# Router products on the raw stream in a two-layer decoder kernel

## The chip, the cores and the metric

The kernel runs on all 8 cores of one Trainium2 chip. Each core computes 2048 of the 16384 output positions (2 sequences of 8192) and a halo of 130 positions ahead of them; no core waits for another. The metric is the time on the device, in microseconds, of the slowest core.

## The reference, cut to what matters

Sixteen learned positions are put ahead of each sequence, and two layers follow, with D = 1024.

```python
h = h + short_conv_mixer(rms_norm(h, g0), ...)            # layer 0
h = h + hierarchical_moe(rms_norm(h, g1), ...)
k, v = shared_kv(h, ...)                                  # layer 1
h = h + sliding_window_attention(rms_norm(h, g3), ..., k, v)
h = h + hierarchical_moe(rms_norm(h, g4), ...)
out = rms_norm(h, g5)[:, 16:]

def rms_norm(x, g):   # x * rsqrt(mean(x*x) + eps) * g
def hierarchical_moe(t):
    g_logits = t @ rg_w + rg_b                            # 4 groups, the best one is taken
    e_logits = t @ re_w + re_b                            # 8 experts in it, the best two
    top_w = softmax(top_v) * softmax(g_logits)[best]
    out = sum over the two of (silu(t @ w_gate[e]) * (t @ w_up[e]) * top_w) @ w_down[e]
```

There are 32 experts, each with D -> 256 -> D. The 36 logits of a token (4 of groups, 32 of experts) are a float32 product of its normalised row with a [1024, 36] matrix, so that the choice of experts is that of the reference.

## The kernel before, in words

The stream h lies in SBUF, transposed and in float32: h[:, c, t] holds channel 128c+p of position t. The program has five stages, with a barrier of all engines behind each of the first four.

**Convolution stage** (phase_conv). Nine tiles, one of 130 positions and eight of 256. For a tile, TensorE computes eight products J_pe (24 matmuls each, L679); ScalarE copies two of their three parts out of PSUM (gcs, gbs), VectorE multiplies and applies the taps (L805, L789, L817), and four output products WOUT_pe (L691) are added to h by VectorE (L828). The order is written out by hand: every engine runs a loop over steps k, one product J per step and eight steps per tile, and in each step its pieces of other tiles, at fixed offsets (OUT_AT, ROUTE_AT). Semaphores keep the engines apart by some two steps. The input tile's own norm (XN_dve, L778) is computed three steps ahead of its products.

**Routing** is attached to each tile, from step ROUTE_AT[d] on, with offsets i in the table STAGE. In the convolution stage: i=0 ScalarE squares the tile (L294); i=1 TensorE sums over the channels with a matrix of ones (L298), and ScalarE makes rstd by Ln and Exp (L303, L305); i=2 and 3 VectorE writes the normalised tile in float32, x32, in eight operations (L434); i=3 and 4 ScalarE casts it to bf16, xnb (L350); i=5 TensorE computes the logits from x32 (L386; a float32 matmul is two instructions in the trace, so 32 for a tile of 256); i=6 VectorE adds the bias and chooses the group (L440 to L450); i=7 and 8 it takes the two best experts (L455 to L465), and TensorE transposes xnb into rows (L411), which ScalarE copies out (L366); i=10 TensorE counts the tokens ahead of each one that go to the same expert (L401, L404), VectorE adds them to the running counts cnt (L469, L471); i=11 GpSimd works out the slots in ten operations (L501 to L510) and VectorE the weights (slotw); i=12 VectorE writes the slot numbers (L483, L484), and GpSimd sends the rows to them by indirect DMA (L163). In the attention stage the offsets are those of the second entry of STAGE, and x32 is a part of arena that this stage also uses for K, V and Q (XH_pool, L1256, XQ_pool, L1264, XH_act, L1491).

**Between the stages.** After the last tile's slots, overflow_dve computes tables of the tokens above 160 per expert on VectorE (L545 to L567), which the gathers of the expert stage need, and then zeroes arena[3] (L569), one of two buffers for weights of overflow units; the other, wov, is zeroed in moe_dve (L1131).

**Expert stages** (phase_moe). For each expert, weights are loaded from HBM (L583, L589), and rows are turned, multiplied and written back. Some overflow units of 128 rows stand between them, with gathered weights (L921). GpSimd issues these loads in program order.

**Attention stage** (phase_stream). The same kind of loop, eight steps per tile. Expert outputs of layer 0 are gathered and added to h (L1600, L1411, L1594), K, V and Q are computed (L1350, L1361) and rotated (L1535 on VectorE, L1243 and L1245 on GpSimd), scores and values follow (L1376, L1390), with a mask applied by VectorE (L1546, L1549), and four output products per tile (L1401) are added to h (L1567) at steps 28, 29, 32 and 33 behind the tile's start. Meanwhile GpSimd copies weights of the next expert stage to bf16 in HBM (L578).

The router's matrix wr and bias rb are loaded by SyncE's queue at the start of the stage (L637, L638 and L1308, L1309), and signal rw0 or rw1.

## Time and profile before

| | us |
|---|---|
| median of 3 runs | 1776.75 |
| lowest, highest | 1771.78, 1777.12 |
| profiled execution, its own time | 1793.17 |
| its span, slowest core (3) | 1792.0 |
| busy: TensorE, VectorE, ScalarE, GpSimd | 1281.2, 850.9, 744.9, 718.9 |
| stages by core 3's timeline: convolution | 0 to 427 |
| first experts | 427 to 808 |
| attention | 808 to 1341 |
| second experts | 1341 to 1690 |
| final norm | 1690 to 1792 |

All profile times below are of core 3, from the start of its span. The profiled execution is longer than the median of the runs, so that a sum of its durations is scaled before it is compared with them. Busy shares are averages over stages with different limits.

### The profile page before, as it was taken

How to read it: one execution, taken by the hardware profiler on the slowest of the kernel's cores; microseconds unless marked ns; L12 is line 12 of the kernel's file. 1: busy time of each engine (PE TensorE's matmuls, PEld its weight loads, DVE VectorE, ACT ScalarE, POOL GpSimd, SP SyncE). 2: the span in 40 equal slices, each digit the busy share in tenths (PEclk: the TensorE clock that was granted, in tenths of full speed). 3: DMA queues.
4: the chain of work that ended last, by engine and by line, in shares of the span. 5: the costliest groups of instructions: out<-in, count | busy, mean ns of one | idle time of the engine just before them, and what ended most of it. 6: DMA issues, size and time to landing. Idle time of an engine off the chain costs nothing.

```text
span 1792.0 us, 33939 instructions; the slowest of 8 cores (1748.6 to 1792.0 us)
## 1 busy us (share of the span) xinstructions
PE 1281.2 (71%) x11490; PEld 989.8 (55%) x11490; DVE 850.9 (47%) x1947; ACT 744.9 (42%) x1197; POOL 718.9 (40%) x889
## 2 busy tenths in 40 slices
PE   3998999864667776871567886778736787788553
PEld 2787788753555564651334555555534566666442
DVE  2567567655222222221357778777552222222277
ACT  2454344432333333332367766666412333333253
POOL 2011432234323223223687667654242233232377
PEclk9899899967888888895678888888758899998855
DMA  9998998963999899779878544435446799999695
GB/s 164 236 141 189 166 128 132 176 120 89 199 224 217 207 221 205 183 212 197 159 139 150 119 112 104 85 75 106 123 154 165 206 247 242 245 252 242 188 314 191
DMA packets 99756, 314.59 MB, mean 176 GB/s; under 512 B 35779, under 2 KB 46403, under 8 KB 89172
## 3 DMA queue, kind: packets, MB, share of 16 engines
q0 software_dynamic: 54336, 178.10, 56.0%
q1 hardware_dynamic: 45252, 134.33, 21.9%
q8 instruction: 96, 1.57, 0.4%
q14 instruction: 72, 0.59, 0.1%
HBM read 566.13 MB, written 163.58 MB: 407 GB/s over the span
## 4 chain that ended last, share of the span: by engine, by line
PE 37%; DMA 25%; DVE 14%; issue 10%; POOL 8%; ACT 4%; DVEq 1%; another core or an unknown queue 0%; POOLq 0%; ACTq 0%; SPq 0%
DMA sb_wov<-wcat,sb_o_rw 11%; PE psb L1008 9%; PE psb L679 6%; DMA sb_arena<-wcat 5%; PE psb L1031 5%; DMA sb_arena<-wcat,sb_o_rw 5%; PE psb L386 4%; PE psb L1350 4%; PE psb L691 2%; PE psb L971 2%; DMA sb_arena<-w_in 2%; PE psb L298 2%; PE psb L1401 1%; POOL sb_y L159 1%; DMA sb_y<-ys,sb_slot 1%
## 5 line engine op out<-in xcount | busy, mean ns | idle before, releaser
L1116 DVE TENSOR_TENSOR sb_hd<-psb,sb_sil 128x256 bf16<-128x256 f32 (+1 forms) x128 | 58.6, 458 | 493.1 <-PE psb L1008 443.7
L1008 PE MATMUL psb<-sb_xT,sb_arena 128*128 128x160 bf16 x2048 | 176.7, 252 | 66.8 <-DMA sb_arena<-wcat 63.8
L679 PE MATMUL psb<-sb_xnA,sb_arena 128*128 128x256 bf16 (+1 forms) x1728 | 206.4, 282 | 20.7 <-DVE sb_xnA L778 12.1
L1008 PEld LDWEIGHTS psb<-sb_xT,sb_arena 128*128 128x128 bf16 x2048 | 164.2, 107 | 92.6 <-issue 91.7
L679 PEld LDWEIGHTS psb<-sb_xnA,sb_arena 128*128 128x128 bf16 x1728 | 171.0, 105 | 46.2 <-issue 22.6
L1031 PE MATMUL psb<-sb_arena,sb_hd 128*128 128x512 bf16 (+1 forms) x640 | 163.2, 385 | 0.6 <-ACT sb_yo L1078 0.3
L1074 ACT ACTIVATE sb_yh<-psb 32x1024 f32<-32x1024 f32 x64 | 64.8, 1012 | 169.2 <-PE psb L1031 166.5
L1064 ACT ACTIVATE sb_sil<-psb 128x256 f32<-128x256 f32 (+1 forms) x128 | 52.7, 412 | 181.3 <-PE psb L1008 171.6
L1055 ACT ACTIVATE sb_xT<-psb 128x1024 bf16<-128x1024 bf16 x64 | 65.6, 1024 | 143.7 <-PE psb L971 137.7
L159 POOL DMA_INDIRECT sb_xo<-xs,sb_o_rx x64 | 65.8, 1028 | 142.9 <-PE psb L971 115.8
L1008 PE MATMUL psb<-sb_xU,sb_wov 128*128 128x128 bf16 x1024 | 74.9, 241 | 64.4 <-DMA sb_wov<-wcat,sb_o_rw 64.3
L1008 PEld LDWEIGHTS psb<-sb_xU,sb_wov 128*128 128x128 bf16 x1024 | 70.3, 109 | 76.9 <-issue 74.2
L163 POOL DMA_INDIRECT xs<-sb_xr,sb_slot x66 | 70.3, 1065 | 87.1 <-DVE sb_slot L484 44.5
L159 POOL DMA_INDIRECT sb_wov<-wcat,sb_o_rw x32 | 32.1, 1002 | 163.0 <-PE psb L1031 146.2
L578 POOL DMA_DIRECT2D wb<-wcat x99 | 53.3, 546 | 99.2 <-PE psb L679 99.0
L159 POOL DMA_INDIRECT sb_arena<-wcat,sb_o_rw x32 | 32.1, 1002 | 151.2 <-PE psb L1031 131.6
L1031 PEld LDWEIGHTS psb<-sb_arena,sb_hd 128*128 128x128 bf16 (+1 forms) x640 | 54.1, 99 | 68.6 <-issue 31.8
L163 POOL DMA_INDIRECT ys<-sb_yo,sb_o_rx x64 | 64.7, 1012 | 66.5 <-ACT sb_yo L1078 36.8
L1008 PE MATMUL psb<-sb_xU,sb_arena 128*128 128x128 bf16 x1024 | 68.5, 230 | 32.0 <-DMA sb_arena<-wcat,sb_o_rw 31.8
L159 POOL DMA_INDIRECT sb_y<-ys,sb_slot x66 | 72.1, 1093 | 43.0 <-PE psb L1411 22.3
L1008 PEld LDWEIGHTS psb<-sb_xU,sb_arena 128*128 128x128 bf16 x1024 | 64.9, 104 | 42.3 <-issue 37.5
L1350 PE MATMUL psb<-sb_xq,sb_arena 128*128 128x256 bf16 x512 | 71.7, 301 | 22.8 <-DVE sb_rp L1535 9.7
(209 smaller groups left out, 2920.2 us busy)
## 6 DMA issues: line engine op xcount, KB each, us to landing
wb<-wcat POOLq DMA_DIRECT2D x99, 512.0 KB, 10.6
sb_arena<-wb SPq DMA_DIRECT2D x33, 1536.0 KB
sb_arena<-wcat POOLq DMA_DIRECT2D x31, 1536.0 KB
ys<-sb_ym SPq DMA_DIRECT2D x64, 512.0 KB
sb_xg<-xs SPq DMA_DIRECT2D x64, 256.0 KB
xs<-sb_zrow SPq DMA_DIRECT2D x1, 10240.0 KB, 121.0
sb_h<-xT POOLq DMA_DIRECT2D x8, 1024.0 KB, 34.0
ys<-sb_yh SPq DMA_DIRECT2D x64, 128.0 KB
```

The source lines that it names most:

```text
L159: return nc.gpsimd.indirect_dma_start(out=out, out_offset=None, in_=src, in_offset=bass.IndirectOffsetOnAxis(ap=idx, axis=0), bounds_check ...
L163: return nc.gpsimd.indirect_dma_start(out=dst, out_offset=bass.IndirectOffsetOnAxis(ap=idx, axis=0), in_=src, in_offset=None, bounds_check ...
L386: mm = nc.tensor.matmul(ps[:, 3584 + 64 * b:3584 + 64 * b + 36], lhsT=B["x32"][:, c, 128 * b:128 * b + 128], rhs=B["wr"][:, c, :], start=( ...
L578: nc.gpsimd.dma_start(out=dst, in_=src).then_inc(S("cp%d%d" % (l, i % 4)), 16)
L679: mm = nc.tensor.matmul(ph(bank, half, n), lhsT=wcol(j, c, part), rhs=xn[ti % 2][:, c, :n], start=(c == 0), stop=(c == NCH - 1))
L1008: mm = nc.tensor.matmul(ps[:, bank * 512 + f * n:bank * 512 + (f + 1) * n], lhsT=w_[:, col:col + 128], rhs=x_[:, c, 0:n], start=(c == 0), ...
L1031: mm = nc.tensor.matmul(ps[0:b - a, (bank + half) * 512:(bank + half + 1) * 512], lhsT=hd[G % 2][:, f, a:b], rhs=w_[:, col:col + 512], sta ...
L1055: nc.scalar.activation(out=xT[gm(l, i) % 5][:, :, 0:128], in_=ps[:, (n % 2) * 512:(n % 2) * 512 + 512].bitcast(BF16).rearrange("p (c x) -> ...
L1064: nc.scalar.activation(out=sil[G % 2][:, :, 0:n], in_=ps[:, 1024:1024 + 2 * n].rearrange("p (f x) -> p f x", f=2), func=AF.Silu).then_inc( ...
L1074: nc.scalar.activation(out=yh[g % 2][:], in_=ps[0:T2, 3072:4096], func=AF.Copy).then_inc(S("y67"), 1)
L1116: nc.vector.tensor_tensor(out=hd[G % 2][:, :, 0:n], in0=ps[:, 1536:1536 + 2 * n].rearrange("p (f x) -> p f x", f=2), in1=sil[G % 2][:, :, ...
L1350: mm = nc.tensor.matmul(ph(4, half, n), lhsT=w3[:, c, col + half * 128:col + half * 128 + 128], rhs=x_[:, c, :n], start=(c == 0), stop=(c ...
```

## The change

- The router's products read h itself. route_gain multiplies the gain of the norm into wr, once per layer, on VectorE ahead of the stage's other work, when rw0 or rw1 shows both loads. rstd is applied to the logits instead: TensorE turns the row rstd into a column per token (a product of one row with a one, signal rtok), VectorE copies it from PSUM (rt) and computes logits * rt + bias, one operation per block of 128 tokens.
- x32 is gone. VectorE's eight normalising operations write xnb in bf16; ScalarE's two casts per tile are gone, and so are the waits between XH_pool and the routing. The logits lie at another place in PSUM (LOGITS).
- The offsets in STAGE are shorter: the rows are sent at i=9 instead of 12, and at i=7 instead of 10. The `elif`s become `if`s, since two pieces can share an offset.
- In the last tile of each layer the slots are computed by VectorE, in eight operations (slots_dve), right behind its counts.
- In the attention stage the last tile's output products stand at steps 28 to 31, and its routing starts two steps earlier (ROUTE_FROM).
- The zeroing of arena[3] moves from overflow_dve to moe_dve, behind XT_dve(0).

```diff
-        STAGE = [dict(route=5, lg=6, top=7, rows=7, dvx=9, place=10, slots=11, send=12, bank=6),
-                 dict(route=4, lg=5, top=6, rows=6, dvx=8, place=8, slots=9, send=10, bank=7)]
+        STAGE = [dict(route=2, lg=3, top=4, rows=5, dvx=6, place=7, slots=8, send=9, bank=6),
+                 dict(route=0, lg=2, top=3, rows=3, dvx=5, place=5, slots=6, send=7, bank=7)]
...
-            elif i in (3, 4):
-                c = 4 * i - 12
-                act.wait_ge(S("rowsT"), b0)
-                act.wait_ge(S("x32"), 8 * D_ + c + 4)
-                nc.scalar.activation(out=B["xnb"][:, c:c + 4, :n], in_=B["x32"][:, c:c + 4, :n], func=AF.Copy).then_inc(S("xnb"), 1)
...
+            if i == g["route"]:
                 pe.wait_ge(S("cnt"), D_)
-                pe.wait_ge(S("lnR"), D_ + 1)
-                pe.wait_ge(S("rw%d" % l), 32)
+                pe.wait_ge(S("rg"), l + 1)
+                pe.wait_ge(S(("hadd", "oadd")[l]), 4 * d + 4)
                 for b in range(nb):
                     for c in range(NCH):
-                        pe.wait_ge(S("x32"), 8 * D_ + c + 1)
-                        mm = nc.tensor.matmul(ps[:, 3584 + 64 * b:3584 + 64 * b + 36], lhsT=B["x32"][:, c, 128 * b:128 * b + 128], rhs=B["wr"][:, c, :],
+                        mm = nc.tensor.matmul(ps[:, LOGITS + 64 * b:LOGITS + 64 * b + 36], lhsT=h[:, c, t0 + 128 * b:t0 + 128 * b + 128], rhs=B["wr"][:, c, :],
                                               start=(c == 0), stop=(c == NCH - 1))
                 mm.then_inc(S("logits"), 1)
+            if i == 2:
+                pe.wait_ge(S("rsR"), D_ + 1)
+                for b in range(nb):
+                    mm = nc.tensor.matmul(ps[:, LOGITS + 128 + b:LOGITS + 129 + b], lhsT=B["rstd"][0:1, 128 * b:128 * b + 128], rhs=c_one32[0:1, 0:1],
+                                          start=True, stop=True)
+                mm.then_inc(S("rtok"), 1)
...
+        def route_gain(l, B):
+            dve.wait_ge(S("rw%d" % l), 32)
+            nc.vector.tensor_tensor(out=B["wr"][:], in0=B["wr"][:], in1=gains[:, (1, 4)[l], :].unsqueeze(2).to_broadcast([128, NCH, 36]),
+                                    op=ALU.mult).then_inc(S("rg"), 1)
...
+                dve.wait_ge(S("rowsT"), blk_id(l, d))
                 for c in range(4 * i - 8, 4 * i - 4):
-                    nc.vector.scalar_tensor_tensor(out=B["x32"][:, c, :n], in0=h[:, c, t0:t0 + n], scalar=gains[:, gi, c:c + 1],
-                                                   in1=B["rstd"][:, :n], op0=ALU.mult, op1=ALU.mult).then_inc(S("x32"), 1)
+                    mm = nc.vector.scalar_tensor_tensor(out=B["xnb"][:, c, :n], in0=h[:, c, t0:t0 + n], scalar=gains[:, (1, 4)[l], c:c + 1],
+                                                        in1=B["rstd"][:, :n], op0=ALU.mult, op1=ALU.mult)
+                mm.then_inc(S("xnb"), 1)
+            if i == g["lg"]:
                 gl, el = B["lg"][:, 0:nb, 0:4], B["lg"][:, 0:nb, 4:36]
+                dve.wait_ge(S("rtok"), D_ + 1)
+                nc.vector.tensor_copy(out=T("rt"), in_=ps[:, LOGITS + 128:LOGITS + 128 + nb].unsqueeze(2)).then_inc(S("rt"), 1)
+                dve.wait_ge(S("rt"), D_ + 1)
                 dve.wait_ge(S("logits"), D_ + 1)
...
+                for b in range(nb):
+                    mm = nc.vector.scalar_tensor_tensor(out=B["lg"][:, b, :], in0=ps[:, LOGITS + 64 * b:LOGITS + 64 * b + 36], scalar=B["rt"][:, b, :],
+                                                        in1=B["rb"][:], op0=ALU.mult, op1=ALU.add)
+                mm.then_inc(S("lg"), 1)
...
+                if d == len(TILES[l]) - 1:
+                    slots_dve(l, d, B)
...
-            if i == STAGE[l]["slots"]:
+            if i == STAGE[l]["slots"] and d < len(TILES[l]) - 1:
...
-            dve.wait_ge(S("table"), 3 * l + 1)
-            nc.vector.memset(arena[:, 3, :].bitcast(F32), 0.0).then_inc(S("table"), 1)
...
                 def conv_dve():
                     dve.wait_ge(S("cw"), 16)
+                    route_gain(0, B)
                     nc.vector.memset(zrow[:], 0.0).then_inc(S("zrow"), 1)
...
                 def moe_dve():
                     XT_dve(0)
+                    dve.wait_ge(S("table"), 3 * l + 1)
+                    nc.vector.memset(arena[:, 3, :].bitcast(F32), 0.0).then_inc(S("table"), 1)
...
+                ROUTE_FROM = [8 * (d + 1) + 34 for d in range(NT - 2)] + [8 * (NT - 1) + 32]
+                STEPS = ROUTE_FROM[-1] + 9
...
-                OUT = (28, 29, 32, 33)
+                OUT = [(28, 29, 32, 33)] * (NT - 1) + [(28, 29, 30, 31)]
...
-                    if ti >= 5:
-                        pool.wait_ge(S("logits"), tile_id(1, ti - 5) + 1)
-                        pool.wait_ge(S("xnb"), 2 * tile_id(1, ti - 5) + 2)
...
                 def stream_dve():
+                    route_gain(1, B)
                     dve.wait_ge(S("tab"), 16)
```

slots_dve computes the same numbers as GpSimd's ten operations; where one of its eight needs the result of another, it waits for it on the semaphore rv:

```diff
+        def slots_dve(l, d, B):
...
+            nc.vector.tensor_tensor(out=T("tt"), in0=T("pos"), in1=row(c_turn), op=ALU.mult).then_inc(S("rv"), 1)
+            nc.vector.scalar_tensor_tensor(out=T("val"), in0=T("pos"), scalar=128.0, in1=row(c_rest), op0=ALU.is_ge, op1=ALU.mult).then_inc(S("rv"), 1)
+            nc.vector.tensor_tensor(out=t2, in0=T("pos"), in1=row(c_base), op=ALU.add).then_inc(S("rv"), 1)
+            dve.wait_ge(S("rv"), at + 1)
+            nc.vector.tensor_tensor(out=T("tt"), in0=T("tt"), in1=row(c_delta), op=ALU.add).then_inc(S("rv"), 1)
...
```

## Rows read from the trace of the kernel before

**Rows 1.** Busy time by stretch: PE, PEld, DVE, ACT, POOL (instructions); PE clock, DMA share, GB/s.
```profile
42.40:120.00 77.60, 73.12 (x704) 64.10 (x705) 43.66 (x120) 35.82 (x103) 7.18 (x12) 0.92 1.02 190
...
1000.00:1240.00 240.00, 185.67 (x1341) 126.80 (x1338) 188.30 (x426) 155.91 (x222) 147.57 (x186) 0.85 0.51 107
```
**Rows 2.** The tile sb_rb: its two loads (durations ns, first and last start us), time to landing.
```profile
L638 SPq DMA_DIRECT2D sb_rb<-rb x1: 595/595/595, 3.4 to 3.4; - x1
L1309 SPq DMA_DIRECT2D sb_rb<-rb x1: 577/577/577, 810.9 to 810.9; - x1
...
DMA to landing us min/median/max: 9.8/24.8/39.8
```
**Rows 3.** Timeline, start of two stages: start, us, engine, line, what [idle before <-releaser].
```profile
14.08 2.21 DVE L778 SCALAR_TENSOR_TENSOR sb_xnA<-sb_h,sb_gains_sb,sb_rstdA 128x130 bf16<-128x130 f32 x8 [3.02 <-ACT sb_rstdA L305]
...
16.44 2.76 PE L679 MATMUL psb<-sb_xnA,sb_arena 128*128 128x130 bf16 x24 [3.33 <-DVE sb_xnA L778]
...
36.12 1.65 PE L679 MATMUL psb<-sb_xnA,sb_arena 128*128 128x130 bf16 x24 [2.00 <-DMA sb_arena<-w_in]
...
38.88 3.25 DVE L778 SCALAR_TENSOR_TENSOR sb_xnA<-sb_h,sb_gains_sb,sb_rstdA 128x256 bf16<-128x256 f32 x8
42.39 23.85 PE L679 MATMUL psb<-sb_xnA,sb_arena 128*128 128x256 bf16 x240 [4.62 <-DVE sb_xnA L778]
...
826.63 0.76 DVE L1573 COPY sb_tab<-sb_mask 128x1024 bf16<-128x1024 bf16 x2 [24.50 <-DMA sb_mask<-mask]
```
**Rows 4.** Timeline, one turn of the convolution loop.
```profile
264.12 3.66 PE L386 MATMUL psb<-sb_wr,sb_xn 128*128 128x36 f32 x32
...
282.85 1.89 ACT L294 ACTIVATE sb_sqR<-sb_h 128x2048 bf16<-128x2048 f32 x1
...
284.89 1.03 PE L298 MATMUL psb<-sb_sqR,sb_onesb 128*128 128x256 bf16 x8 [2.24 <-ACT sb_sqR L294]
```
**Rows 5.** Timeline, tail of the convolution stage.
```profile
352.44 2.78 PE L679 MATMUL psb<-sb_xnA,sb_arena 128*128 128x256 bf16 x24
...
379.27 0.69 DVE L828 TENSOR_TENSOR sb_h<-psb,sb_h 128x512 f32<-128x512 f32 x1 [0.17 <-DVE sb_r_em L450]
...
388.77 5.41 PE L386 MATMUL psb<-sb_wr,sb_xn 128*128 128x36 f32 x24 [0.99 <-DVE sb_xn L434]
...
394.29 0.23 DVE L440 TENSOR_TENSOR sb_r_lg<-psb,sb_rb 128x72 f32<-128x72 f32 x1 [3.31 <-PE psb L386]
...
401.37 0.19 DVE L471 TENSOR_TENSOR sb_cnt<-psb,sb_cnt 128x32 f32<-128x32 f32 x1
...
406.55 0.29 DVE L483 TENSOR_REDUCE sb_r_sf<-sb_r_pick 128x4 f32<-128x128 f32 x1 [3.78 <-POOL sb_r_pick L510]
...
423.00 2.62 DVE L569 MEMSET sb_arena<- 128x3072 f32 x1 [0.78 <-DVE sb_o_rw L567]
```
**Rows 6.** Lines L448 and L1600 (durations ns min/median/max), then the timeline of one attention turn.
```profile
L448 DVE TENSOR_TENSOR sb_r_gm<-sb_r_gm,sb_r_tm x17: 163/168/5251, 125.1 to 1310.4; 128x8 f32<-128x8 f32 x16, 128x4 f32<-128x4 f32 x1
...
L1600 DVE SCALAR_TENSOR_TENSOR sb_y<-sb_y,sb_slotw x17: 1270/1471/5039, 832.2 to 1149.2; 128x1024 f32<-128x1024 f32 x17
...
1129.90 4.86 DVE L448 TENSOR_TENSOR sb_r_gm<-sb_r_gm,sb_r_tm 128x8 f32<-128x8 f32 x1
...
1130.24 4.30 POOL L1256 TENSOR_TENSOR sb_arena<-sb_h,sb_rstdK 128x1024 f32<-128x1024 f32 x2
...
1137.74 0.59 PE L1390 MATMUL psb<-sb_PT,sb_Vp 128*128 128x512 bf16 x1 [7.28 <-DVE sb_PT L1549]
```
**Rows 7.** Timeline, tail of the attention stage.
```profile
1292.05 0.69 DVE L1567 TENSOR_TENSOR sb_h<-psb,sb_h 128x512 f32<-128x512 f32 x1 [0.39 <-PE psb L1401]
...
1301.75 7.01 PE L386 MATMUL psb<-sb_wr,sb_arena 128*128 128x36 f32 x32 [3.10 <-DVE sb_arena L434]
...
1308.88 0.23 DVE L440 TENSOR_TENSOR sb_r_lg<-psb,sb_rb 128x72 f32<-128x72 f32 x1 [4.50 <-PE psb L386]
```
**Rows 8.** Timeline, start of the second expert stage.
```profile
1364.12 3.57 PE L1008 MATMUL psb<-sb_xU,sb_wov 128*128 128x128 bf16 x32 [12.91 <-DMA sb_wov<-wcat,sb_o_rw]
```

More of the change, by code:

```diff
@@ L315, in dispatch_buffers @@
             B["rb"] = sb(stack, "rb", [128, 36], F32)
-            B["x32"] = x32
             B["xnb"] = sb(stack, "xnb", [128, NCH, TW], BF16)
@@ L331, in build_program @@
         nrv = [0]
+        LOGITS = 3840
         def dispatch_act(l, d, i, B):
@@ L343, in dispatch_act @@
             elif i == 1:
-                act.wait_ge(S("x32"), 8 * D_)
+                act.wait_ge(S("xnb"), 2 * D_)
+                act.wait_ge(S("rt"), D_)
                 RS_act("R", D_, B["rstd"], g["bank"], n)
-            elif i in (3, 4):
-                c = 4 * i - 12
-                act.wait_ge(S("rowsT"), b0)
-                act.wait_ge(S("x32"), 8 * D_ + c + 4)
-                nc.scalar.activation(out=B["xnb"][:, c:c + 4, :n], in_=B["x32"][:, c:c + 4, :n], func=AF.Copy).then_inc(S("xnb"), 1)
-            elif i == g["top"]:
+            if i == g["top"]:
                 act.wait_ge(S("gsh"), D_ + 1)
@@ L394, in dispatch_pe @@
                 rows_pe(l, d, 1, B)
-            elif i == g["place"]:
+            if i == g["place"]:
                 pe.wait_ge(S("xr"), b0 + nb)
@@ L451, in dispatch_dve @@
                                           in1=T("gm").unsqueeze(3).to_broadcast([128, nb, 4, 8]), op=ALU.add))
-            elif i - g["top"] in (0, 1):
+            if i - g["top"] in (0, 1):
                 s_, v_ = (("sel1", "v1"), ("sel2", "v2"))[i - g["top"]]
@@ L465, in dispatch_dve @@
                     nc.vector.tensor_tensor(out=T("dv"), in0=T("v2"), in1=T("v1"), op=ALU.subtract).then_inc(S("dv"), 1)
-            elif i == g["place"]:
+            if i == g["place"]:
                 dve.wait_ge(S("place"), D_ + 1)
@@ L484, in dispatch_dve @@
                 nc.vector.tensor_copy(out=slot[l][:, blk0:blk0 + nb, :], in_=B["sf"][:, 0:nb, :]).then_inc(S("slot"), 1)
+        def slots_dve(l, d, B):
+            nb = TILES[l][d][1] // 128
+            T = lambda k: B[k][:, 0:nb, :]
+            row = lambda ap: ap.unsqueeze(1).to_broadcast([128, nb, 32])
+            at = nrv[0]
+            nrv[0] += 7
+            t2 = B["pick"][:, 0:nb, 1, :]
+            dve.wait_ge(S("slot"), tile_id(l, d))
+            nc.vector.tensor_tensor(out=T("tt"), in0=T("pos"), in1=row(c_turn), op=ALU.mult).then_inc(S("rv"), 1)
[3 more added lines that the diff above has]
+            nc.vector.tensor_tensor(out=T("tt"), in0=T("tt"), in1=row(c_delta), op=ALU.add).then_inc(S("rv"), 1)
+            dve.wait_ge(S("rv"), at + 3)
+            nc.vector.tensor_tensor(out=T("val"), in0=T("val"), in1=t2, op=ALU.add).then_inc(S("rv"), 1)
+            dve.wait_ge(S("rv"), at + 4)
+            nc.vector.scalar_tensor_tensor(out=T("tt"), in0=T("pos"), scalar=float(CAP), in1=T("tt"), op0=ALU.is_ge, op1=ALU.mult).then_inc(S("rv"), 1)
+            dve.wait_ge(S("rv"), at + 6)
+            nc.vector.tensor_tensor(out=T("val"), in0=T("val"), in1=T("tt"), op=ALU.add).then_inc(S("rv"), 1)
+            dve.wait_ge(S("rv"), at + 7)
+            nc.vector.tensor_tensor(out=B["pick"][:, 0:nb, :, :], in0=B["sel"][:, 0:nb, :, :],
+                                    in1=T("val").unsqueeze(2).to_broadcast([128, nb, 2, 32]), op=ALU.mult).then_inc(S("pick"), 1)
         nrp = [0]
@@ L1182, in phase_stream @@
                 rden = [sb(st, "rden%d" % i, [64, 512], F32) for i in range(2)]
-                B = dispatch_buffers(st, 1, x32)
-                STEPS = 8 * (NT - 1) + 34 + 11
+                B = dispatch_buffers(st, 1)
+                ROUTE_FROM = [8 * (d + 1) + 34 for d in range(NT - 2)] + [8 * (NT - 1) + 32]
+                STEPS = ROUTE_FROM[-1] + 9
                 blks = [t0 + b0 for (t0, n) in tiles for b0 in range(0, n, 128)]
@@ L1437, in stream_pe @@
                         for o in range(4):
-                            for ti in tiles_at(k, OUT[o], 1):
-                                OPROJ_pe(ti, o)
+                            for ti in range(1, NT):
+                                if k == 8 * ti + OUT[ti][o]:
+                                    OPROJ_pe(ti, o)
                         for hf in (1, 0):
@@ L1584, in stream_dve @@
                         for o in range(4):
-                            for ti in tiles_at(k, OUT[o], 1):
-                                oadd_dve(ti, o)
+                            for ti in range(1, NT):
+                                if k == 8 * ti + OUT[ti][o]:
+                                    oadd_dve(ti, o)
                         for hf in (1, 0):
```

33 lines of the change are left out of this document (11 added, 22 removed).

## The prediction

> **What bounds the kernel now.** I read the page first (busy shares by 40 slices, then the chain that ended last), then busy time by stage, then the timeline at the start, in one turn of each loop and at both tails, each time asking which wait ends last. The program is five stages in a row, with a barrier behind each. The convolution stage (0 to 427 us) is bound by TensorE: after the first 42.4 us it is busy 73.12 of 77.6 us [rows 1]. Its last 30 us, and those of the attention stage, are a serial chain that routes one last tile, through VectorE, TensorE and GpSimd in turn. The two expert stages wait for weight transfers, one of them 12.91 us [rows 8], but they begin when that chain ends, so a tail that is shorter moves everything behind it. The attention stage is bound by no single engine: TensorE 185.67 and VectorE 188.30 of 240 us [rows 1].
>
> **Start of the convolution stage.** route_gain is put ahead of everything in conv_dve, and it waits for both router loads (rw0 at 32). They are late: the bias was issued at 3.4 and landed 39.8 us later, at 43.2 (of its two loads this is the slow one [rows 2]). Before, VectorE asked for them only at the first logits, behind 120 us, so this was hidden. Now its wait holds the zeroing of zrow and u and the first normalised tile XN_dve(0), queued behind it on VectorE, and TensorE waits for that. XN_dve(0) started at 14.08 [rows 3]. It now starts at 43.2 plus about 0.45 for the multiply (128x288, an estimate from the 0.42 of 128x256 two-operand work) and about 1 for the two memsets: 44.7. The first products start 2.4 later as before (14.08 to 16.44), at 47.1. Then come the four products of tile 0, two at 2.7 and two at 1.65 (the two levels in [rows 3]), some 3 for tile 1's squares and sums between them, 1.1 to VectorE's XN of tile 1 (37.8 to 38.9), and 3.5 for that until TensorE starts (38.88 to 42.39): 47.1 + 5.4 + 3.3 + 3 + 1.1 + 3.5 = 63.4, of which about 1 overlaps. That is 62 against 42.39: **20 us later**. It isn't 29, since the weight transfers that TensorE waited for in between have landed. Bounds: 17 with all products at 1.65, 22 with all at 2.7. Behind 42.4 TensorE had 4.5 idle us in 77.6, so nothing absorbs it. In the attention stage the same wait is covered: issued at 810.9 and landed 9.8 later, 820.7, while VectorE's first operation there waited for the mask until 826.63 [rows 2, 3].
>
> **The convolution loop.** Taken off: 34 casts to bf16 on ScalarE, which wait for nobody's sake but their own. The two times four normalising operations stay on VectorE, with bf16 out. Added per tile: four instructions on TensorE for rtok, at 0.11 each as the router's 32 took 3.66 [rows 4], 0.44 us; on VectorE the copy rt with its wait and one operation more for the logits, 0.5 us. The stage's own slack decides the rest. TensorE lost 2.24 us per tile before the norm sum, because the square on ScalarE started at 282.85, behind a tap that waited for VectorE, which was in the chain of the top-2 [rows 4]. The new order moves that chain from steps 5 to 7 of the eight to steps 2 to 4, where it meets the four bf16 writes (step 2: about 1.5 of products, 1.7, and 2.7 of logits and group choice, 5.8 us in a step of 3.5). ScalarE at stage 4 now waits for transposes that TensorE issues one step later, and the copies gcs and gbs of the next product are queued behind that wait. My estimates for steps 0 to 7, from the durations in one turn of the timeline, are for VectorE 2.0, 3.1, 5.8, 4.0, 5.2, 3.3, 3.7, 2.4 (29.5 us) and for TensorE 3.5, 6.6, 3.5, 4.4, 4.8, 4.8, 4.5, 2.6 (34.7). Laid against each other, VectorE, held for 1.6 by gcs in step 4, ends step 6 about 36 us from the turn's start, when product 7 is done at 34.7; the square starts 1 us later, so that TensorE again waits about 2 us at the norm sum, and VectorE has caught up in the next step 0. The other small waits go. I take 0.3 us per tile less, **-2 us**, with -8 to +16 as bounds (the whole 2.24 saved in four tiles; 2 us more in each of eight).
>
> **Tail of the convolution stage.** T0 = 355.2, when the last product ends [rows 5]. Before: logits of the last tile at T0+39.1, counts at T0+46.4. Now tile 7's routing products and its em are done earlier and no longer stand between the output products: h of the last tile is ready near T0+19.3 instead of T0+24.8 [rows 5], 5.5 less. The square, the norm sum (1.9 each) and Ln/Exp (1.0) follow, then the router's products, which need no rstd any more but stand behind the norm sum on TensorE: 7.0 at the slow level (24 of 32 took 5.41 [rows 5]). Then rtok and rt about 1. Sum: logits at T0+32, **-7.3**. Slots: GpSimd's ten operations stood between the counts at 401.6 and VectorE's next at 406.55, 5.0 us [rows 5]. VectorE does eight, at a pitch of 0.33 where one waits for the other, 2.3, but the 1.1 of slotw, which ran beside GpSimd, now stands ahead of send: **-1.6**. The memset of arena[3], 2.62 and 0.4 around it, leaves the path: XT_dve(0) follows the table directly, **-3.0**. It is covered: GpSimd issues five gathers of rows (6.5 us) before it asks for that memset. Sum -12, bounds -14 and -9.
>
> **The attention loop.** With x32 gone from the shared buffer, ScalarE is freed of two casts per tile and of the waits ahead of them. In four tiles the operation L448, with a median of 0.168, took up to 5.25 us, in one 4.86: it started just ahead of GpSimd's 4.30 us of XH and ended with it. TensorE then stood 7.28 us, until L1549 [rows 6]. The logit chain moves from step 7 to step 4, away from XH. If that stall went for good, 4.7 us per tile would go. But what is queued behind it is L1549 and L1600, which also read two operands from SBUF, and L1600, with a median of 1.47, itself took up to 5.04 [rows 6]. The Trainium skill (SBUF — State Buffer, "Who interferes with whom") says that a VectorE instruction with two SBUF inputs and a GpSimd instruction that reads SBUF exclude each other for a whole instruction; by that rule, the stall moves to the next such operation. Besides, GpSimd's slots and scatters (10 us) move from behind XQ to ahead of its second half. Followed through the turn from 1128: VectorE comes to L1600 without its logit chain and is held there until 1134.5, 3.5 us earlier than it was done with the stall and the rest of the chain (1138.0); with the top-2 gone from the next steps it is 6 us early at K's rotation. GpSimd, with slots and scatters ahead of it, ends the second half of XQ near 1156, though, 1.5 us later than before, and the logit chain now stands in step 4 between two rotations. What is left is 1.2 us per tile in four tiles: **-5 us**, bounds -20 and +8.
>
> **Tail of the attention stage.** The last tile's output products stand in four steps in a row, and tile 6's chain is two to three stages shorter: the last oadd, at 1292.05 before, comes some 4.5 us earlier. From there to the logits it took 16.8 (1292.05 to 1308.88), with 7.01 for the router's products and a send in between [rows 7]. Now these products stand ahead of the norm sum: 0.9 + 3.5 to 7.0 + 1.9 + 1.1 + 0.8 + 0.3, so 8.5 to 12; I take 11.8, 5 less: -9.5 in all. Slots -1.6 and memset -3.0 as above: **-14**, bounds -17 and -10. The first overflow unit of the second expert stage waited for its gather, issued behind the memset of wov, and that comes 3 us earlier with the rest, its 12.91 us of waiting with it [rows 8].
>
> **Sum** in the profiled execution (1793.17 us; span 1792.0): +20 - 2 - 12 - 5 - 14 = -13, 1780. That execution is 0.9% above the median of 1776.75, so I scale: **1764 us**. Own range 1753 to 1775.
>
> **Rivals.** Crowded loop (slower): in the convolution stage VectorE or ScalarE lets TensorE wait in steps 4 to 7, 2 to 3.5 us per tile, 16 to 28 us. From 1.6 us per tile on, the whole gain is gone; at 22 us in place of -2 it ends at 1787. For it: VectorE's idle time in the loop is small and all work is in order; against it: products may run about two steps ahead.
> No wait at the start: the bias lands before it is asked for. 33 us less, 1744. Against it: the 39.8 us are measured, and TensorE needs XN.
> The attention loop is freed for good (the stall is gone, ScalarE no longer held): 15 more off, 1749. For it: 7.28 us of TensorE's idle time per tile; against it, L1600.
> The expert stages wait for transfers anyway: the memsets are worth nothing, -7 in all, 1770.
>
> **Chances.** Forecast 0.43; crowded loop 0.25; no wait 0.07; freed loop 0.12; experts hide it 0.13. What this measurement can tell from no change is 0.3%, 5 us. Faster 0.37 + 0.07 + 0.12 + 0.07 = 0.63; same 0.04 + 0.06 + 0.06 = 0.16; slower 0.02 + 0.19 = 0.21. The range, 1745 to 1788, leaves out 1 in 10 on either side.
>
> **What would show it.** Start: sb_xnA's first operation near 45 and VectorE idle there on the DMA of rb. Loop: tile pitch 37.5 and the idle time before the norm sum. Tails: logits of the last tile 7 and 9.5 us closer to the last product. L448 at 0.17, and L1600 or L1549 above 3. I am wrong if the pitch exceeds 39, or if the first XN starts before 30.

## The result: slower by 1.6%, and the profile after

The kernel after the change takes 1801.24 us (median of 5 runs, 1799.47 to 1842.11) against 1775.31 us before (5 runs beside it). The ratio is 1.0157, with a 95% interval of 1.0118 to 1.0196. The forecast was 1764, with a range up to 1788: wrong in sign, and outside the range. In some executions of any of these kernels the cores of one die, or of both, show a lower granted clock and take longer (1842.11 is one); every ratio with its interval leaves these executions out, the medians and the highest times do not.

Where the time went can be read by cutting each profiled execution at marks that all kernels share: first and last starts of the product lines. The table is the mean over the eight cores of one execution each; all numbers are first or last starts of lines, in us, and their differences. J is the convolution's product (L679 before, L712 after), "expert" the first L1008 or L1042, "output" L1401 or L1436.

```
stretch                                    before   after  change  predicted
start to tile 1's first product J            42.8    53.1   +10.3        +20
that to the last product J                  311.8   311.1    -0.7         -2
last J to the first expert product           72.0    63.9    -8.1        -12
first expert stage, to first output product 520.1   518.2    -1.9          0
first to last output product (attention)    333.6   361.0   +27.4         -5
last output to second expert stage           49.9    42.3    -7.6        -14
second expert stage and final stage         445.3   443.4    -1.9          0
whole                                      1775.5  1793.0   +17.5        -13
```

The page of the slowest core after says less than this table:

```profile
PE 1297.6 (72%) x11556; PEld 999.9 (55%) x11556; DVE 842.5 (46%) x1998; ACT 711.8 (39%) x1163; POOL 708.3 (39%) x869
```

ScalarE lost 33 us of work (744.9 on the page before) and TensorE gained 16 (1281.2), and neither tells where the 20 us between the slowest cores' spans (1792.0 and 1812.3) come from.

Every row for which a change was predicted, but one, went the predicted way; the attention loop alone turns -9.9 into +17.5. The first expert stage's row holds also the start of the attention stage.

The start on core 1, the slowest after (span 1812.3). Timeline, to be laid beside [rows 3]: start, us, engine, line, what, then the idle time before it and what ended it.

```profile
35.60 0.46 DVE L419 TENSOR_TENSOR sb_wr<-sb_wr,sb_gains_sb 128x288 f32<-128x288 f32 x1 [29.48 <-DMA sb_rb<-rb]
...
37.33 2.22 DVE L811 SCALAR_TENSOR_TENSOR sb_xnA<-sb_h,sb_gains_sb,sb_rstdA 128x130 bf16<-128x130 f32 x8 [0.17 <-DVE sb_u L829]
...
39.69 5.36 PE L712 MATMUL psb<-sb_xnA,sb_arena 128*128 128x130 bf16 x48 [26.99 <-DVE sb_xnA L811]
...
55.67 4.51 PE L712 MATMUL psb<-sb_xnA,sb_arena 128*128 128x256 bf16 x27 [5.25 <-DVE sb_xnA L811]
```

VectorE stands idle for 29.48 us on a bias of 18 KB, with the first normalised tile queued behind it: the wait that was predicted, and shorter.

The attention loop. What TensorE waited for on core 3 between 950 and 1340 us, first before, then after (us in total, times, longest):

```profile
PE psb L1390 <- DVE sb_PT L1549: 33.3, 8, 7.6
...
PE psb L401 <- DVE sb_r_selb L464: 7.5, 4, 2.3
PE psb L1350 <- POOL sb_xq L1264: 5.8, 4, 2.4
```

```profile
PE psb L414 <- DVE sb_xnb L439: 45.2, 8, 6.0
PE psb L1385 <- POOL sb_xq L1299: 16.0, 4, 5.6
...
PE psb L1425 <- DVE sb_PT L1585: 14.8, 5, 5.9
```

A new wait heads the list: the transposes of the routed rows (L414) wait for xnb (L439), once per tile, 5.6 us each, where before ScalarE had cast xnb two and three steps ahead of them. This is not the stall of VectorE behind GpSimd: the last four of the eight waits, 4.8 to 5.9 us, come after 1200 us, where no operation of VectorE is held up any more. One turn on core 1 shows how; VectorE and TensorE in order of time:

```profile
1069.71 1.66 DVE L439 SCALAR_TENSOR_TENSOR sb_xnb<-sb_h,sb_gains_sb,sb_rstdR 128x256 bf16<-128x256 f32 x4
1070.49 1.91 PE L1436 MATMUL psb<-sb_OT,sb_arena 128*128 128x256 bf16 x16
1071.29 0.15 DVE L445 COPY sb_r_den<-psb 128x2 f32<-128x2 f32 x1
...
1073.83 0.23 DVE L460 TENSOR_TENSOR sb_r_em<-sb_r_lg,sb_r_gm 128x64 f32<-128x64 f32 x1
1074.23 0.87 DVE L1595 TENSOR_TENSOR sb_OT<-psb,sb_rden 64x256 bf16<-64x256 f32 x2 [0.17 <-DVE sb_r_em L460]
1075.13 0.69 DVE L1582 TENSOR_TENSOR sb_PT<-sb_PT,sb_tab 128x1024 bf16<-128x1024 bf16 x1
1075.74 1.41 DVE L1571 TENSOR_TENSOR sb_rp<-psb,sb_cs 128x256 f32<-128x256 f32 x4
1077.07 0.68 DVE L1603 TENSOR_TENSOR sb_h<-psb,sb_h 128x512 f32<-128x512 f32 x1
1077.67 1.85 DVE L439 SCALAR_TENSOR_TENSOR sb_xnb<-sb_h,sb_gains_sb,sb_rstdR 128x256 bf16<-128x256 f32 x4
1079.66 1.01 PE L414 MATMUL psb<-sb_identb,sb_xnb 128*128 128x128 bf16 x8 [7.26 <-DVE sb_xnb L439]
```

VectorE is busy throughout: four bf16 writes (step 2), the logit chain (still step 2), then of step 3 OT, the mask on the scores (L1582), the rotation and oadd, and as the last work of step 3 the other four writes. TensorE's step 3 asks for them at its own end. It had finished its step's products at 1072.4 and had nothing else in order. I read the lists so that every engine of this stage then loses the lead that it had. In the same 240 us as in [rows 1] VectorE's busy time falls from 188.30 to 161.41, in part because less work gets done (TensorE's instructions fall from 1341 to 1266), at nearly the same granted clock (0.84, before 0.85):

```profile
1000.00:1240.00 240.00, 179.57 (x1266) 122.03 (x1267) 161.41 (x394) 137.79 (x200) 143.27 (x189) 0.84 0.44 96
```

### The profile page after: what moved, and what is told of

Its sections match the earlier page's. It is cut to its first block, busy times and chain, and to the rows that moved or that the text cites. A ratio compares the mean times of both kernels' runs of the same rounds, so it can differ in the third digit from the quotient of the medians.

```text
span 1812.3 us, 33939 instructions; the slowest of 8 cores (1774.1 to 1812.3 us)
## 1 busy us (share of the span) xinstructions
PE 1297.6 (72%) x11556; PEld 999.9 (55%) x11556; DVE 842.5 (46%) x1998; ACT 711.8 (39%) x1163; POOL 708.3 (39%) x869
## 4 chain that ended last, share of the span: by engine, by line
PE 43%; DMA 20%; DVE 13%; issue 9%; POOL 6%; ACT 4%; another core or an unknown queue 4%; DVEq 1%; SPq 0%; ACTq 0%; POOLq 0%
PE psb L1042 10%; DMA sb_wov<-wcat,sb_o_rw 9%; PE psb L712 9%; PE psb L1065 6%; DMA sb_arena<-wcat,sb_o_rw 5%; PE psb L1385 4%; PE psb L383 3%; PE psb L724 2%; PE psb L1005 2%; PE psb L1436 2%; DMA sb_rb<-rb 2%; DVE sb_xnb L439 2%; DVE sb_rp L1571 1%; PE psb L298 1%
## 5 line engine op out<-in xcount | busy, mean ns | idle before, releaser
L712 PE MATMUL psb<-sb_xnA,sb_arena 128*128 128x256 bf16 (+1 forms) x1728 | 200.2, 276 | 42.8 <-DVE sb_xnA L811 40.1
L1042 PE MATMUL psb<-sb_xT,sb_arena 128*128 128x160 bf16 x2048 | 174.1, 248 | 67.4 <-DMA sb_arena<-wcat 41.0
L1042 PEld LDWEIGHTS psb<-sb_xT,sb_arena 128*128 128x128 bf16 x2048 | 159.0, 105 | 95.8 <-issue 94.7
L712 PEld LDWEIGHTS psb<-sb_xnA,sb_arena 128*128 128x128 bf16 x1728 | 165.8, 102 | 66.7 <-issue 45.8
L1065 PE MATMUL psb<-sb_arena,sb_hd 128*128 128x512 bf16 (+1 forms) x640 | 167.0, 391 | 3.5 <-issue 2.7
L1042 PE MATMUL psb<-sb_xU,sb_wov 128*128 128x128 bf16 x1024 | 76.4, 244 | 42.9 <-DMA sb_wov<-wcat,sb_o_rw 30.1
L1042 PEld LDWEIGHTS psb<-sb_xU,sb_wov 128*128 128x128 bf16 x1024 | 72.1, 111 | 55.7 <-issue 53.1
L1385 PE MATMUL psb<-sb_xq,sb_arena 128*128 128x256 bf16 x512 | 76.3, 314 | 26.9 <-POOL sb_xq L1299 21.9
L1042 PE MATMUL psb<-sb_xU,sb_arena 128*128 128x128 bf16 x1024 | 70.8, 234 | 30.1 <-DMA sb_arena<-wcat,sb_o_rw 27.4
L1042 PEld LDWEIGHTS psb<-sb_xU,sb_arena 128*128 128x128 bf16 x1024 | 66.9, 106 | 41.0 <-issue 37.0
## 6 DMA issues: line engine op xcount, KB each, us to landing
sb_h<-xT POOLq DMA_DIRECT2D x8, 1024.0 KB, 31.5
```

The costliest lines, as they stand in the source:

```text
L712: mm = nc.tensor.matmul(ph(bank, half, n), lhsT=wcol(j, c, part), rhs=xn[ti % 2][:, c, :n], start=(c == 0), stop=(c == NCH - 1))
L1042: mm = nc.tensor.matmul(ps[:, bank * 512 + f * n:bank * 512 + (f + 1) * n], lhsT=w_[:, col:col + 128], rhs=x_[:, c, 0:n], start=(c == 0), ...
L1065: mm = nc.tensor.matmul(ps[0:b - a, (bank + half) * 512:(bank + half + 1) * 512], lhsT=hd[G % 2][:, f, a:b], rhs=w_[:, col:col + 512], sta ...
L1385: mm = nc.tensor.matmul(ph(4, half, n), lhsT=w3[:, c, col + half * 128:col + half * 128 + 128], rhs=x_[:, c, :n], start=(c == 0), stop=(c ...
```

## Experiments

All times are compared with the kernel before, run beside them on the same chip (medians 1777.3 to 1778.3). "Stretch" is the first to the last output product, the mean over eight cores of one execution.

**The start: a1_gain_late.** Edit to the kernel after:

```
                     dve.wait_ge(S("cw"), 16)
-                    route_gain(0, B)
...
                     for k in range(STEPS):
+                        if k == 8:
+                            route_gain(0, B)
```

> The multiplication of the router's weights by the gains (route_gain(0)) is moved from the head of VectorE's queue to step 8 of the convolution loop; all else as in the kernel after. Theory (the start is a real cost, as predicted, but the smaller one): the first products of tile 1 go back from a mean of 53.1 us to 42.8 as before, the first expert stage begins some 10 us earlier (428.1 to 418), and the time falls by 8 to 12 us, to about 1790, still slower than before by 0.5 to 1%. Rival (transfers of expert weights hide the start): the expert stage begins earlier but ends at the same time, and the time stays within 3 us of 1801. Rival (the start is the whole loss): 1775 or less.

Measured 1791.28 us, ratio 1.0067 (1.0041 to 1.0094). Tile 1's first product is at 40.4, the first expert product at 419.0 instead of 428.1. The start was a real cost of 10 us; it is neither hidden in the expert stages nor the main loss.

**TensorE's question, one step later: a2_rows_later.** Edit to the attention stage's steps alone (the start as in the kernel after):

```
-  dict(route=0, lg=2, top=3, rows=3, dvx=5, place=5, slots=6, send=7, bank=7)
+  dict(route=0, lg=2, top=4, rows=4, dvx=6, place=6, slots=7, send=8, bank=7)
```

> In the attention stage the transposes of the routed rows, the top-2, the placement, slots and sends all come one step later than in the kernel after (rows and top at step 4 in place of 3), so that TensorE asks for xnb a step after VectorE writes it. Theory (TensorE's wait of 5 to 7 us per tile for the second half of xnb is what makes the attention loop 27 us longer): that wait (45 us in eight tiles) nearly goes, the stretch from the first to the last output product falls from 361 us to 335 to 345, and the time is about 1780 (1775 to 1788). Rival (VectorE is simply behind in these steps, so TensorE waits for it at the next product of another kind, the masked scores or the rotation): the wait changes its name, the stretch stays above 355, the time within 5 us of 1801. Rival (GpSimd's late XQ is the cause): little, as XQ's waits of 16 us stay; up to -8 us as the sends now stand behind the first half of XQ only.

Measured 1776.62 us, ratio 0.9959 (0.9918 to 0.9999). The stretch is 321.3 us, 40 less than after and 12 less than before: more than was expected, and both rivals fell. The wait for xnb on core 3 is down to 8.1. A new one heads the list: the placement (L404) waits for the top-2. The timeline of core 1 shows what stands behind some of it:

```profile
PE psb L404 <- DVE sb_r_selb L474: 29.3, 6, 6.8
...
PE psb L1425 <- DVE sb_OT L1595: 13.9, 8, 3.9
...
PE psb L414 <- DVE sb_xnb L439: 8.1, 3, 5.3
```

```profile
1072.22 5.41 DVE L469 TENSOR_TENSOR sb_r_sel<-sb_r_sel,sb_r_tm 128x64 f32<-128x64 f32 x1
...
1072.46 2.18 POOL L1291 TENSOR_TENSOR sb_arena<-sb_h,sb_rstdK 128x1024 f32<-128x1024 f32 x1
...
1075.12 2.19 POOL L1291 TENSOR_TENSOR sb_arena<-sb_h,sb_rstdK 128x1024 f32<-128x1024 f32 x1
...
1077.73 0.23 DVE L474 TENSOR_TENSOR sb_r_selb<-sb_r_sel 128x64 bf16<-128x64 f32 x1
...
1078.11 0.19 PE L404 MATMUL psb<-sb_r_selb,sb_triu 128*128 128x32 bf16 x1 [6.93 <-DVE sb_r_selb L474]
```

An operation of 0.23 us took 5.41, ending 0.3 us after GpSimd's second half of XH. On core 3 three of the four long waits of L404 (6.0 to 6.8 us) follow such an operation; the fourth, of 5.9, does not.

**The same question, answered earlier: c4_xnb_early.** TensorE's order stays, VectorE's changes (start mended as in a1):

```
-            if i in (2, 3):
+            for hf in (((0,), (1,)) if l == 0 else ((0, 1), ()))[i - 2] if i in (2, 3) else ():
...
-                for c in range(4 * i - 8, 4 * i - 4):
+                for c in range(4 * hf, 4 * hf + 4):
```

> The kernel after with route_gain(0) at step 8, and VectorE writes both halves of xnb of the attention stage at step 2, ahead of the logit chain, in place of one at 2 and one behind the chain at 3. TensorE's order stays, with the rows at step 3. Theory (TensorE waits because it asks at step 3 for what VectorE writes last in its own step 3): the wait for xnb falls from 45 us to 10 to 20 (what is left is the wait for lg, since the rows share a bank with the logits), the stretch of the output products from 360 us to 335 to 345, the time from 1791 to 1768 to 1778. Rival (only a whole step more for TensorE helps): the wait goes over to lg whole, the time stays within 5 us of 1791.

Measured 1777.30 us, ratio 1.0000 (0.9962 to 1.0039); stretch 342.9, against 359.5 in a1. The wait at L414 goes from 45.2 to 7.3 and is one for the logits now. With a2 this shows the cause from both sides: whether TensorE asks later or VectorE answers earlier, most of the loss goes: 40 and 17 us of the stretch.

**GpSimd's sends: a3_send_later.** Only `slots=6, send=7` becomes `slots=8, send=9`.

> Only GpSimd's slots and scatters of the attention stage are moved, from steps 6 and 7 to steps 8 and 9, behind both halves of XQ as in the kernel before; TensorE's and VectorE's orders stay as in the kernel after. Theory (TensorE waits for xnb): the wait for xnb of 45 us stays; the waits for sb_xq (10 to 22 us in the stage) shrink to 5 to 8, worth 5 to 10 us: 1791 to 1796. Rival (GpSimd's delay of XQ is what makes VectorE late and so the xnb wait too): both waits go, and the time falls by 20 to 27 us to about 1777. Third: no change, 1801, as TensorE takes the wait elsewhere.

Measured 1805.31 us (4 runs, 1795.14 to 1813.15), ratio 1.0120 (1.0063 to 1.0176). The wait for xnb stays, and is even longer (core 3: 54.4 us in eight instead of 45.2; core 1: 56.1), and the waits for sb_xq are gone from the head of the list. The stretch is 351.3, 10 less than after, yet the time did not follow; on the time this run decides nothing, but it excludes the rival by which XQ was the cause of all.

**All three: a4_rows_send_gain** (start, rows one step later, slots and sends at 8 and 9).

> All three at once: route_gain at step 8 of the convolution loop, rows, top-2 and placement of the attention stage one step later, slots and sends behind XQ. Theory: the terms add, -10, -20 and -5: about 1765 (1758 to 1775), 0.5% faster than before, since both tails keep their gain of about 8 us each. Rival (waits only change places in the attention loop): 1785 to 1791.

Measured 1777.83 us, ratio 0.9958 (0.9924 to 0.9993). By the ratio that is 1771 us, inside the expected range, but the three terms do not add: the start gives its 10 us (first expert product at 418.8), while the stretch is 330.6 instead of the 321.3 of a2. The later sends cost 9 us here and gained 10 in a3. What stands against what on GpSimd's queue in the one and not in the other was not followed further.

**The two that add: b1_rows_gain** (a1 and a2 together).

> The kernel after with two of its orders mended: route_gain(0) at step 8 of the convolution loop, and the attention stage's rows, top-2 and placement one step later, slots and sends at 7 and 8 (with slots and sends at 8 and 9 the stretch between first and last output product was 330.6 us instead of 321.3). Theory (the two terms are independent and add): first expert stage starts near 419 us in place of 430, stretch of the output products 321 us, time 10 us under 1776.6: 1766 (1762 to 1771), 0.5 to 0.9% faster than before. Rival (what is won at the start is lost in the expert stages, which wait for transfers): 1775 to 1779.

Measured 1761.99 us, ratio 0.9898 (0.9871 to 0.9926); stretch 320.1, first expert product at 419.8. The two terms add: against a2 the ratio falls by 0.6%, 11 us.

**The top-2 earlier than the rows: b2_top_early.** As b1, with `top=3, dvx=5`, and ScalarE's copy tied to the step of the transposes:

```
             if i == g["top"]:
                 ...
+            if i == g["rows"]:
                 rows_act(l, d, 0, B)
```

> As the one before, but the top-2 chain stays on VectorE at steps 3 and 4 and the rows are transposed and copied at 4 and 5, so that the placement at step 6 finds selb a whole step old (ScalarE's copy of the rows is tied to the step of the transposes instead of the top-2). Theory (every product of TensorE that asks for what VectorE wrote in the step before costs a wait, since VectorE runs more than a step behind): the wait of 28 us in seven tiles for selb falls under 10, and the loop gains 5 to 15 us more: 1751 to 1761. Rival (VectorE is held by GpSimd's XH for 5 us per tile whatever stands there, and TensorE then waits for PT, OT or the rotation instead): the waits change names, 1764 to 1769. A loss is possible if the chain meets the four bf16 writes.

Measured 1762.54 us, ratio 0.9901 (0.9869 to 0.9934). The wait for selb is gone from the list as expected, but the stretch rose to 330.1: waits for y (L1640, 10.7 us), the rotation (10.4) and PT (8.1) came in its place, which was the rival. The convolution loop, in which the same edit moves ScalarE's copy from step 4 to 5, took 310.0 us instead of 317.6. Two opposite effects in one run; the next takes the good one alone.

**ScalarE's copy in the convolution loop: c1_rows_act** (b1 with the edit just shown, top=4 kept).

> b1_rows_gain with one more edit: ScalarE copies the first block of rows at the step in which TensorE transposes it, and no longer at the step of the top-2. In the attention stage both are step 4, so nothing changes; in the convolution stage it moves from step 4 to 5. Theory (ScalarE, held at step 4 for transposes that TensorE issues at step 5, keeps back the copies gcs and gbs, and this costs the convolution loop 6 to 7 us): from tile 1's first product to the last product 310 to 312 us as in b2_top_early (310.0) in place of 316 to 318 (a1, a2, b1), time 1753 to 1757. Rival (the 7 us of b2_top_early were chance of that execution, since the kernel after itself had 311): 316 us again and 1762.

Measured 1755.23 us (1751.57 to 1762.26), ratio 0.9883 (0.9847 to 0.9919). The convolution loop took 309.1 us, between 305.9 and 311.2 on the eight cores. What ScalarE waited for between 62 and 350 us on core 3, in the kernel after, in b1 and in c1:

```profile
ACT sb_xr L364 <- PE psb L414: 9.8, 6, 2.4
```

```profile
ACT sb_xr L364 <- PE psb L414: 10.2, 6, 2.4
```

```profile
ACT sb_cv L768 <- DVE sb_u L841: 96.5, 59, 4.9
ACT sb_gcs L763 <- PE psb L713: 67.8, 25, 10.5
ACT sb_xnA L294 <- DMA sb_h<-xT: 1.4, 1, 1.4
ACT sb_rstdR L303 <- PE psb L298: 0.9, 1, 0.9
```

The wait for the transposes is off the list. With the same convolution code as the kernel after this loop took 316.4 (a2), 316.6 (a1) and 317.6 us (b1), so ScalarE's wait cost some 7 us there. That the execution after itself had 311.1 goes with the clock. Busy time between 62 and 350 us, the third number from the end being the granted clock: core 5 of the kernel after (its loop took 305.6 us), core 5 of a1 (315.7) and core 3 of c1 (308.9):

```profile
62.00:350.00 288.00, 266.86 (x2465) 236.59 (x2463) 189.78 (x593) 124.06 (x326) 70.88 (x127) 0.97 0.81 154
```

```profile
62.00:350.00 288.00, 266.26 (x2342) 233.52 (x2340) 185.77 (x583) 117.81 (x302) 70.73 (x128) 0.93 0.89 156
```

```profile
62.00:350.00 288.00, 270.19 (x2405) 238.04 (x2403) 190.94 (x597) 120.33 (x312) 71.18 (x130) 0.94 0.92 161
```

Four of the five cores of the kernel after with 0.96 or 0.97 took 306 to 310 us (the fifth 313.7), its three cores with 0.93 or 0.94 took 314 to 317, as all eight of a1 did with 0.92 or 0.93 (315 to 318). c1 needs 306 to 311 at 0.93 to 0.95. In the time of the whole, c1's gain over b1 is 0.15% and not clear of the intervals.

**The old order: b3_old_order.** The attention stage keeps the raw-stream products and the bf16 rows, but with the steps of before (route=4, lg=5, top=6, rows=6, place=8, slots=9, send=10), the last tile's routing two steps later as for the others, and the wait for the logits ahead of the copy rt; start as in a1.

> The attention stage of the kernel after with the steps of before (route=4, lg=5, top=6, rows=6, dvx=8, place=8, slots=9, send=10, last tile as the others), route_gain(0) at step 8: the products on the raw stream, the bf16 rows and the freed ScalarE stay, the reordering goes. Theory (the reordering alone made the attention loop longer): no wait for xnb, stretch of the output products 325 to 335 us (before 333.6), its end to the second expert stage 48 to 50 us as before in place of 42; time 1765 to 1775. Rival (the bf16 writes on VectorE and the shared port make the loop longer whatever the order): the stretch stays above 345, time above 1782.

Measured 1775.30 us, ratio 0.9994 (0.9965 to 1.0023). The stretch is 333.3, before it was 333.6: without the reordering nothing is lost in this stretch, and the casts taken off ScalarE gain nothing. The loss came from the new steps. The granted clock does not explain it: between 950 and 1280 us it was 0.85 on the mean of the cores before, 0.83 after and 0.84 in b3. The time is that of before although the tail of the convolution stage is 10 us shorter (61.8 us from the last J to the first expert product, before 72.0); 4 us of this went into the convolution loop (315.5, before 311.8), and the rest was not followed.

**The tails alone: b4_tails_only and c3_tails_again**, the kernel before with the last tile's slots on VectorE and the memset behind XT_dve(0); and **c2_tails_undone**, c1 with both put back.

> The kernel before with only two parts of the change: the last tile's slots on VectorE, and the zeroing of arena[3] behind XT_dve(0). Theory (both stand on the serial chain at the stage's end, and all behind moves with it): from the last tile's placement to the first expert product 26.6 us becomes 21.5 in the convolution stage and 26.1 becomes 21 in the attention stage; the time falls by 8 to 11 us, a ratio of 0.994 to 0.996. Rival (the expert stages wait for their transfers anyway): the two marks move, but the time falls by under 3 us.

> The same kernel as b4_tails_only (the kernel before with only these two parts of the change), once more, since its interval there reached from -0.5 to +0.3%. Theory (on the path): 1768 to 1771, ratio 0.995. Rival (absorbed): 1776 to 1780, ratio above 0.998.

> c1_rows_act with the slots of the last tile back on GpSimd and the zeroing of arena[3] back ahead of the barrier. Theory (the chain at the stage's end is on the path that sets the end): from the last placement to the first expert product 26 to 27 us in both stages in place of 21, and the time is 8 to 11 us above c1_rows_act. Rival (the expert stages absorb it): the marks move, the time is within 3 us of c1_rows_act.

The marks moved as predicted: from the last placement to the first expert product 26.6 us became 21.5 (convolution) and 26.1 became 20.6 (attention) in b4, and in c2 on core 3 they are back at 26.6 and 26.2. The times: 1779.11 us, ratio 0.9991 (0.9952 to 1.0030); again 1772.00, 0.9980 (0.9946 to 1.0014); c2 1775.05, 0.9942 (0.9904 to 0.9980) where c1 had 0.9883, so 0.6% or 10 us more, with intervals that overlap. The gain at the marks is shown; that all of it reaches the end is not: b4 and c3 say 2 and 4 us, each give or take 6 to 7, nearer to the rival; c2 says 10, where the theory had it. The expert stages did not visibly take the gain back: in b4 and c3 the first expert stage's row of the table at the top was 512.6 and 515.6 us (before 520.1), the second's 442.5 and 445.2 (before 445.3), in one execution each.

## Why the prediction was wrong, step by step

**The attention loop (-5; measured +27.4) is the step that failed.** It followed VectorE and GpSimd through a turn and asked when they would be done. It never laid TensorE's row of the table beside them: `rows=3` asks, in one and the same step, for what VectorE writes at the end of its step 3, behind a logit chain that now stands in step 2. Before, xnb was cast in steps 3 and 4 and asked for in step 6. In the convolution section the same question was asked of ScalarE ("waits for transposes that TensorE issues one step later"); here it was not, and the stated bound of +8 had no such case. What the runs showed in its place is a wait for xnb of 45.2 us in eight tiles (5.6 per tile), which a2 and c4 took away in two ways. The crowded loop was a rival in the wrong stage.

**The stall that moves** was right in kind and about right in size. L448 took up to 5.25 us before [rows 6]. After the change its successor L458 never exceeds 0.168, and L1585, with a median of 0.693, takes up to 5.875, L1638 up to 4.71; in a2 it is L469 with 5.42. The predicted lines (L1549 and L1600, now L1585 and L1638) are the ones hit. In this the trace agrees with the Trainium skill (SBUF — State Buffer, "Who interferes with whom"), by which a VectorE instruction with two SBUF inputs contends with a GpSimd instruction that reads SBUF. The prediction took the exclusion to last for one instruction; L469 waited through two of GpSimd's operations, 2.18 and 2.19 us with 0.48 us between them, and why it did not start in between stays open. The rival of a loop that is freed for good is refuted, by b3 also.

**The start (+20; measured +10.3).** The mechanism was right, the landing of the bias was mis-sized. XN_dve(0) started at 35.1 us on average, not at 44.7 (26.25 to 41.80 on the eight cores), 21.3 later than before, and of that 11 us were won back up to tile 1's product, as the sum had it (30.6 against 20). "I am wrong if the first XN starts before 30" came true on core 3 alone. One landing, on one core of one execution, was taken for a constant; on the other cores of the same execution it took 31.5 to 41.3 us.

**The convolution loop (-2; measured -0.7)** came near by luck. ScalarE's wait for the transposes, which the working names (VectorE held for 1.6 by gcs) and takes to cost TensorE nothing, cost some 7 us until c1 took it away. In the one execution of the table a higher granted clock went with most of it gone (0.93 to 0.97 on the cores between 62 and 350 us, in a1 0.92 to 0.93); in a1, a2 and b1 the row would be +5 to +6. That is inside the bounds of -8 to +16, and a small piece of the crowded loop. The pitch of the middle tiles, from square to square (L294), was 37.3 to 39.0 on seven cores, but 40.5 twice on core 6, above the 39 that had been named as a sign of being wrong.

**The tail of the convolution stage (-12; measured -8.1).** Core 3, from the last product on, beside [rows 5]:

```profile
355.22 2.78 PE L712 MATMUL psb<-sb_xnA,sb_arena 128*128 128x256 bf16 x24
...
379.36 0.69 DVE L862 TENSOR_TENSOR sb_h<-psb,sb_h 128x512 f32<-128x512 f32 x1 [0.38 <-PE psb L724]
...
383.07 6.59 PE L383 MATMUL psb<-sb_wr,sb_h 128*128 128x36 f32 x32
...
391.04 0.42 DVE L449 SCALAR_TENSOR_TENSOR sb_r_lg<-psb,sb_r_den,sb_rb 128x36 f32<-128x36 f32 x2 [0.17 <-DVE sb_r_den L445]
...
398.30 0.19 DVE L481 TENSOR_TENSOR sb_cnt<-psb,sb_cnt 128x32 f32<-128x32 f32 x1
...
418.74 3.44 PE L1042 MATMUL psb<-sb_xT,sb_arena 128*128 128x160 bf16 x32
```

With T0 = 358.0 the logits come at T0+33.0 (predicted 32, before 39.1) and the first expert product at T0+60.7 (before 72.1): -11.4, as predicted. The mean is less because of cores 0 and 1, which needed 68.1 and 72.0 from the last product's start. On core 1 VectorE stood 8.92 us ahead of L445 although TensorE's products for it had ended; the trace names no releaser, and this stays open.

**The tail of the attention stage (-14; measured -7.6).** 4.5 of the 14 belonged to an earlier last oadd, which lies in the loop's row and was lost there. The rest, 9.6, fell 2 short. The predicted 11.8 from the last oadd to the logits was met (1288.43 to 1300.31), but VectorE's second half of xnb stands ahead of the top-2:

```profile
1288.43 0.69 DVE L1603 TENSOR_TENSOR sb_h<-psb,sb_h 128x512 f32<-128x512 f32 x1 [0.19 <-PE psb L1436]
...
1300.31 0.42 DVE L449 SCALAR_TENSOR_TENSOR sb_r_lg<-psb,sb_r_den,sb_rb 128x36 f32<-128x36 f32 x2 [0.17 <-DVE sb_r_den L445]
...
1302.86 1.67 DVE L439 SCALAR_TENSOR_TENSOR sb_xnb<-sb_h,sb_gains_sb,sb_rstdR 128x256 bf16<-128x256 f32 x4
...
1309.69 0.19 PE L404 MATMUL psb<-sb_r_selb,sb_triu 128*128 128x32 bf16 x1 [1.43 <-ACT sb_xr L364]
...
1310.42 0.19 DVE L481 TENSOR_TENSOR sb_cnt<-psb,sb_cnt 128x32 f32<-128x32 f32 x1
```

Logits to counts took 10.1 us instead of the 7.2 of before, and the placement waited last for ScalarE's copy of the second block. The sum had no term for either. The slots and the memset were worth 5.4 us (predicted 4.6). The wait of the first overflow unit for its gather came along with the rest, as predicted: 12.67 us beside the 12.91 of [rows 8].

```profile
1353.80 3.57 PE L1042 MATMUL psb<-sb_xU,sb_wov 128*128 128x128 bf16 x32 [12.67 <-DMA sb_wov<-wcat,sb_o_rw]
```

**The rows outside the attention loop** that had a forecast add up to -8 predicted and -6.1 measured. That they agree is luck as well: 9.7 us less at the start stand against 3.9 and 6.4 us less gained in the tails.

## What to carry to other kernels

When work is moved in a step table, write for each value the step in which one engine writes it and the step in which another asks for it, for every engine in the row, and where the difference is zero, expect a wait in every turn: here 5 to 7 us in each of eight tiles, and one step more brought the ratio from 1.0157 to 0.9959. Such a table says nothing of the clock: compare the granted clock of a stretch before a row of one execution is called a gain. A wait put ahead of an engine's first work costs what the transfer needs, and that is a spread over cores and executions, not one number. A part that frees an engine on which little waits was worth nothing here (b3), and the parts are best timed one by one: the mended order keeps both tails and ends 1.2% under the kernel before.

## What the runs showed of the hardware

The same small load of the bias, issued at 3.4 us on the same queue, landed 31.5 to 41.3 us later on the eight cores before and 21.0 to 36.6 us after. In a1, where VectorE starts as before, it took 20.3 to 32.0, so the change is not what made it faster. In a1, b1 and c1, whose starts are the same, it took 20.3, 31.7 and 30.6 us on core 3: between executions alone it moves by some 10 us.

The stall of VectorE behind GpSimd's two halves of XH has nearly the same length whatever it hits. On core 3 it took L448 (0.17 us, before), L1585 (0.69, after) and L469 (0.23, a2) to 4.6 to 5.9 us in two or three turns each, and L1600 or L1638 (1.4) to 3.7 to 5.0 in two turns of each kernel. In a few other turns, before and after, it was 2.1 to 2.6.
